# The MLP's normed tiles transposed by DMA instead of by TensorE

### Which function is being tuned?

```python
h = rmsnorm(x, norm1_g) * (1 + sc1) + sh1
m, gla_new, conv_new = mixer(h, ...)          # gated linear attention + short convolution
x = x + g1 * m
h = rmsnorm(x, norm2_g) * (1 + sc2) + sh2     # the normed tiles of the MLP
f = jnp.square(jax.nn.relu(h @ w_up)) @ w_down    # w_up 1024 x 4096, w_down 4096 x 1024
x = x + g2 * f
y = rmsnorm(x, final_g)
```

### What does the change do?

The 17 MLP tiles are no longer transposed by TensorE. SyncE issues one DMA transpose for each tile from xn (SBUF) to h2T (SBUF), and VectorE then applies scale and shift in place in h2T; for the sample tile VectorE multiplies into tmpG and GpSimd adds, as before. The tiles of the mixing sub-layer stay as they were. The waits for a PSUM bank become waits for the DMA (in_T) or for VectorE (h2_ready).

```diff
@@ pe_order @@
-        if k == LAST:
-            yield "T", NT
         yield "r", k
...
-        yield "T", (k + 1 if k < LAST else NT + 1)
+        if k < LAST:
+            yield "T", k + 1
...
         if u < NU:
             yield "up", u
-            for n in norms_in(u):
-                yield "T", n
@@ build_program @@
+        in_T, h2_ready = [sem(f"in_T{i}") for i in range(2)], sem("h2_ready")
+        h2_scaled = sem("h2_scaled")
...
+        def h2_tile(j):
+
+            return h2T[(j // 2) % 2][:, :, (j % 2) * 128:(j % 2 + 1) * 128]
+
+        def transposed(n):
+
+            return in_T[n % 2], 16 * len([m for m in range(NT, n + 1) if m % 2 == n % 2])
+
+        def h2_count(j):
+            return len([m for m in range(j + 1) if m != SPOS])
@@ tensor_program, "up" @@
                         for j in block_tiles(b8):
-                            emptied(("T", NT + j))
+                            pe.wait_ge(h2_ready, h2_count(j))
@@ scalar_program, "sq" @@
+                    elif i >= NT + 2:
+                        act.wait_ge(*transposed(i - 2))
                     elif i > 1:
                         filled(("T", i - 2))
@@ vector_program @@
+                elif what == "T":
+
+                    dve.wait_ge(modpost, 4)
+                    for j in (7,):
+                        emptied(("mod", j))
+                    dve.wait_ge(*transposed(i))
+                    j = i - NT
+                    if j == SPOS:
...
+                        dve.tensor_tensor(out=by_seq(tmpG[:, :]), in0=h2_tile(j).rearrange("p k (s t) -> p k s t", s=16), in1=mod_bc(2),
+                                          op=ALU.mult).then_inc(h2_scaled, 1)
+                    else:
+                        for kc in range(8):
+                            d = dve.tensor_scalar(out=h_dst(i, kc), in0=h_dst(i, kc), scalar1=modT[:, 2, kc, 0:1],
+                                                  scalar2=modT[:, 3, kc, 0:1], op0=ALU.mult, op1=ALU.add)
+                        d.then_inc(h2_ready, 1)
@@ sync_program @@
+            def transpose(n):
+
+                sp.wait_ge(xn_ready, n + 1)
+                if n > NT + 3:
+                    filled(("up", NE * ((n - NT) // 2 - 2) + NE - 1, 1))
+                else:
+                    filled(("o", SPOS))
+                sp.dma_start_transpose(out=h2_tile(n - NT), in_=xn[n % 2][:, :]).then_inc(in_T[n % 2], 16)
...
+                if k == LAST:
+                    transpose(NT)
+                    transpose(NT + 1)
                 if k == NT:
...
             store_x1(LAST)
             load_x(NT + 4)
+            transpose(NT + 2)
+            transpose(NT + 3)
             for j in range(NT):
                 n = NT + j
+                if j % 2 == 0 and n + 4 < 2 * NT:
+                    transpose(n + 4)
                 sp.wait_ge(fin_done, j + 1)
...
                 if n + NX < 2 * NT:
                     load_x(n + NX)
+                if j % 2 == 1 and n + 4 < 2 * NT:
+                    transpose(n + 4)
```

More of the change, by code:

```diff
@@ L180, in bank_uses @@
         if what == "T":
[L181 to L184, removed]
+            use(("T", i), 7)
         elif what == "sel":
@@ L745, in scalar_program @@
                     x = xr[(NT + i) % NX]
-                    filled(("T", max(n for n in range(NT, min(NT + 2 * (i // 2) + 4, 2 * NT)) if n % 2 == 0)))
+                    act.wait_ge(*transposed(max(n for n in range(NT, min(NT + 2 * (i // 2) + 4, 2 * NT)) if n % 2 == 0)))
                     act.wait_ge(y_added, 2 * (i + 1))
@@ L864, in vector_program @@
                                       op0=ALU.mult).then_inc(xn_ready, 1)
-                elif what == "T":
+                elif what == "T" and i < NT:
                     b = U["T", i][0]
[L867 to L871, removed]
+                    dve.wait_ge(modpost, 2)
+                    for j in (1,):
+                        emptied(("mod", j))
@@ L872, in vector_program @@
                     filled(("T", i))
-                    sc, sh = (0, 1) if i < NT else (2, 3)
-                    if i in (SPOS, NT + SPOS):
+                    if i == SPOS:
                         for half in range(2):
                             take_tmp(half)
-                            tmp_read[half] = (mod_s, 1 if i < NT else 2)
-                        dve.tensor_tensor(out=by_seq(tmpG[:, :]), in0=by_seq(pbb[b]), in1=mod_bc(sc), op=ALU.mult).then_inc(free[b], 1)
+                            tmp_read[half] = (mod_s, 1)
+                        dve.tensor_tensor(out=by_seq(tmpG[:, :]), in0=by_seq(pbb[b]), in1=mod_bc(0), op=ALU.mult).then_inc(free[b], 1)
@@ L880, in vector_program @@
                     else:
                         for kc in range(8):
-                            d = dve.tensor_scalar(out=h_dst(i, kc), in0=pbb[b][:, kc * 128:(kc + 1) * 128], scalar1=modT[:, sc, kc, 0:1],
-                                                  scalar2=modT[:, sh, kc, 0:1], op0=ALU.mult, op1=ALU.add)
+                            d = dve.tensor_scalar(out=h_dst(i, kc), in0=pbb[b][:, kc * 128:(kc + 1) * 128], scalar1=modT[:, 0, kc, 0:1],
+                                                  scalar2=modT[:, 1, kc, 0:1], op0=ALU.mult, op1=ALU.add)
@@ L884, in vector_program @@
                         d.then_inc(free[b], 1)
+                elif what == "T":
+                    dve.wait_ge(modpost, 4)
+                    for j in (7,):
+                        emptied(("mod", j))
+                    dve.wait_ge(*transposed(i))
+                    j = i - NT
+                    if j == SPOS:
+                        for half in range(2):
+                            take_tmp(half)
+                            tmp_read[half] = (mod_s, 2)
+                        dve.tensor_tensor(out=by_seq(tmpG[:, :]), in0=h2_tile(j).rearrange("p k (s t) -> p k s t", s=16), in1=mod_bc(2),
[5 more added lines that the diff above has]
+                        d.then_inc(h2_ready, 1)
@@ L1100, in gpsimd_program @@
                 elif what == "T":
-                    emptied(("T", i))
+                    if i == SPOS:
+                        emptied(("T", i))
+                    else:
+                        pool.wait_ge(h2_scaled, 1)
                     if i == SPOS:
```

### What does the profiler show before the change?

One profiled execution on the slowest core, in us unless ns is written; L12 is line 12 of the kernel. 1 busy time (PEld: TensorE's weight loads), 2 busy tenths in 40 slices (PEclk: granted clock), 3 DMA queues, 4 the chain that ended last, 5 costly groups with the idle time before them and its releaser, 6 DMA issues.

```text
span 914.9 us, 19944 instructions; the slowest of 8 cores (907.2 to 914.9 us)
## 1 busy us (share of the span) xinstructions
PE 826.0 (90%) x7386; PEld 575.9 (63%) x7386; DVE 367.3 (40%) x747; ACT 305.2 (33%) x798; POOL 258.3 (28%) x282
## 2 busy tenths in 40 slices
PE   0157799999899999998999999999999999999995
PEld 0135377767566777765656666666666666666663
DVE  0113246545655655663235324253242523434132
ACT  2002245454345645642223223232232222422121
POOL 4111345666556756661102002020010201002021
PEclk9988789999899999999999999999999999999998
DMA  9999416644276292149980202002020110201010
GB/s 174 194 172 173 77 47 194 141 107 117 48 195 141 85 186 82 61 103 178 181 167 24 70 1 93 1 25 70 1 92 1 37 57 1 93 1 47 1 44 28
DMA packets 16983, 80.28 MB, mean 88 GB/s; under 512 B 2020, under 2 KB 2804, under 8 KB 12152
## 3 DMA queue, kind: packets, MB, share of 16 engines
q0 software_dynamic: 5184, 37.78, 24.1%
q1 hardware_dynamic: 11704, 41.21, 13.7%
HBM read 96.65 MB, written 20.12 MB: 128 GB/s over the span
## 4 chain that ended last, share of the span: by engine, by line
PE 86%; DMA 6%; issue 2%; DVE 2%; ACT 2%; POOL 1%; another core or an unknown queue 1%; POOLq 0%; ACTq 0%; DVEq 0%
PE pb L399 54%; PE pb L564 26%; DMA wmix<-w_in_C 4%; DMA wpre<-w_ada 2%; PE pb L433 2%; PE pb L427 1%; PE pb L459 1%; DVE h2T L882 0%; PE pb L478 0%; PE pb L497 0%; PE pb L525 0%; PE pb L491 0%; PE pb L507 0%; PE pb L493 0%
## 5 line engine op out<-in xcount | busy, mean ns | idle before, releaser
L399 PE MATMUL pb<-hT,wmix 128*128 128x128 bf16 (+1 forms) x2312 | 149.4, 227 | 21.0 <-DMA wmix<-w_in_H 4.9
L1211 POOL TENSOR_TENSOR xr<-xr,tmpG 128x512 f32<-128x512 f32 x34 | 42.1, 1269 | 423.1 <-DVE tmpG L1003 423.1
L399 PEld LDWEIGHTS pb<-hT,wmix 128*128 128x128 bf16 (+1 forms) x2312 | 139.2, 101 | 28.9 <-issue 25.7
L399 PE MATMUL pb<-h2T,wpre 128*128 128x256 bf16 (+1 forms) x1152 | 124.8, 267 | 0.1
L399 PE MATMUL pb<-h2T,wmix 128*128 128x256 bf16 (+1 forms) x1152 | 124.8, 267 | 0.0
L399 PEld LDWEIGHTS pb<-h2T,wmix 128*128 128x128 bf16 x1152 | 107.7, 98 | 19.4
L399 PEld LDWEIGHTS pb<-h2T,wpre 128*128 128x128 bf16 x1152 | 107.4, 98 | 18.8 <-issue 0.2
L742 ACT ACTIVATE er<-pb 128x512 f32<-128x512 f32 x68 | 40.6, 597 | 235.1 <-PE pb L399 235.1
L1156 POOL TENSOR_TENSOR xr<-xr,tmpG 128x512 f32<-128x512 f32 x34 | 43.0, 1265 | 122.0 <-DVE tmpG L904 121.8
L742 ACT ACTIVATE u_p<-pb 128x512 f32<-128x512 f32 x68 | 40.6, 597 | 83.5 <-PE pb L399 83.5
L399 PE MATMUL pb<-wmix,hT 128*128 128x512 bf16 x272 | 67.1, 392 | 0.0
(11 more groups left out here) (153 smaller groups left out, 1145.4 us busy)
## 6 DMA issues: line engine op xcount, KB each, us to landing
wpre<-w_ada POOLq DMA_DIRECT2D x12, 1024.0 KB, 12.5
x_spill<-xr SPq DMA_DIRECT2D x17, 512.0 KB, 3.1
xr<-x_spill SPq DMA_DIRECT2D x17, 512.0 KB, 4.0
xr<-xp SPq DMA_DIRECT2D x16, 512.0 KB, 4.0
yp<-xr SPq DMA_DIRECT2D x16, 512.0 KB, 3.5
wpre<-w_up POOLq DMA_DIRECT2D x4, 1024.0 KB, 11.4
wmix<-w_up POOLq DMA_DIRECT2D x4, 1024.0 KB, 20.7
wmix<-w_down POOLq DMA_DIRECT2D x4, 1024.0 KB, 21.7
```

The source lines that it names most:

```text
L399: m = pe.matmul(out, lhsT=lhsT(kc), rhs=rhs(kc), start=(kc == 0), stop=(kc == nk - 1))
L1211: pool.tensor_tensor(out=x[:, half * 512:(half + 1) * 512], in0=x[:, half * 512:(half + 1) * 512], in1=tmpG[:, half * 512:(half + 1) * 512 ...
```

### What were the times without the change?

| | us |
|---|---|
| median of 3 runs (lowest, highest) | 917.33 (916.14, 917.77) |
| profiled execution, its own time | 916.39 |
| span of its slowest core (core 5) | 914.9 |
| PE busy | 826.0 (90%) |
| VectorE, ScalarE, GpSimd busy | 367.3, 305.2, 258.3 |
| chain that ended last: PE, DMA, issue | 86%, 6%, 2% |
| store of x1 (x_spill<-xr, 512 KB), median to landing | 3.1 |
| load of x1 (xr<-x_spill, 512 KB), median to landing | 4.0 |
| DMA share, 420 to 460 us / 520 to 900 us | 1.01 to 1.04 / 0.10 |

### What did the forecast say?

TensorE's work was taken to set the time from 520 us on, with waits for tiles 17 to 20 before. 917.3 - 5.9 + 16.7 + 3 gave about 931 us, range 921 to 948.

### Did it help?

New time over old: 1.0481, so slower.

With the change the kernel takes 960.63 us (959.97 to 961.52, 4 runs) against 916.74 us (915.34 to 917.77, 4 runs) on the same chip: a ratio of 1.0481, 95% interval 1.0462 to 1.0499. It is slower by 43.9 us. The profiled core's span went from 914.9 to 958.4 us.

The account below looks back on a forecast made before the run.

Parts of the forecast that it names:

- The gain of TensorE's 0.45 us for a tile: Each group of eight transposes taken off TensorE frees 0.45 us; from the third block on this is pure gain.
- A landing of 4 us on quiet DMA engines: A DMA transpose was estimated at 4 us from issue to landing, by the medians of 512 KB stores and loads.
- the transpose beside the weight loads: Last mixing tile: tile 18, sent at about 402.2 us, takes 8 us under load and is scaled by 412, not 406.
- the last mixing tile at 3 to 6 us: VectorE's wait for tiles 17 and 18 costs about 6 us; half may be hidden later, so 3 counted.
- much slower transposes: Upper case: transposes of some 10 us each would make the time 945 us.
- the top of the range, 948 us: The upper end of the predicted time, whose range was 921 to 948 us.
- VectorE's fixed order: Last mixing tile: VectorE waits for tiles 17 and 18 ahead of the output gating; 3 us counted.
- The wait at the second MLP block: Tile 19 waits for the last x1 store, tile 20 follows its scaling; block starts 16.7 us late, TensorE idle.
- 5.9: TensorE's gain in us from the 13 transpose groups that go from the third block on.

### Why the direction was right and the size wrong

The main cause of the 43.9 us is one DMA: the transpose of tile 18, one of the two tiles of the first MLP block. It was issued in the last mixing tile, just as six weight loads of 1 MB started, took 41.6 us to land, and TensorE stood still for 41.5 us behind it. The reason is its packets, the pieces in which the engines move a DMA. It moves 256 KB as 1024 packets of 256 bytes, 64 for each of the 16 DMA engines. While the loads ran, their queue and that of the transpose moved packet for packet (671 beside 664 in 30 us), and a packet of a weight load is 8 KB and took 0.76 us on average. The six loads bring 48 such packets to an engine, fewer than 64, so at one packet for one the transpose could not end before all six loads had; by the packet records the last packet of the loads started at 439.96 us and the last of the transpose at 440.75 us. With the loads held back until the tile had landed, the wait was 5.4 us and the kernel took 930.74 us. With the same 256 KB copied in rows of 2 KB, and not transposed, the wait was 12.9 us (932.12 us); with such a plain copy in pieces of 256 bytes it was 41.5 us again (958.49 us).

The Trainium skill, page "DMA: Bandwidth & Descriptors", section "Queues, rings and completion order", says that each DMA engine goes round the queues that have work, at the granularity of a packet of some 9 to 17 descriptors. This trace agrees that they take turns; but by its count, 664 beside 671, a turn was one piece of 256 bytes for one of the loads' pieces, not a group of pieces.

Point by point:

- **The gain of TensorE's 0.45 us for a tile was right.** The blocks in which no weights load any more gave 0.48 us for each tile, and with only the 13 later tiles moved to DMA the kernel was faster, 909.67 us against 915.72, a ratio of 0.9933 (0.9913 to 0.9953).
- **A landing of 4 us on quiet DMA engines was about right.** The median of all 17 was 3.1 us.
- **The step that failed: the transpose beside the weight loads was priced at 8 us, and thus the last mixing tile at 3 to 6 us.** It took 41.6 us, and TensorE waited 41.5 us there. I had sized it by its bytes, from stores and loads of 512 KB, but beside the queue of the loads the number of its packets counted. My bound on "much slower transposes", 10 us each, was wrong by the same step, and so was the top of the range, 948 us.
- **That VectorE's fixed order would hand the delay on was right.** The output gating stands behind the scaling in place, and the mixing output's transpose and all TensorE work behind it waited. But the order alone cost little: with it unchanged and the loads held back, the wait was 5.4 us.
- **The wait at the second MLP block was put at 16.7 us and came to 7.3 us, on another path.** The forecast had the last x1 store, among weight loads, hold back the transpose of tile 19. But the long stall had let the first six loads finish, so SyncE was past that store after 5.2 us (before, 23.7 us), and tile 19 waited for its own normalization, which came in VectorE's order only at 491.99 us. It then met the last four loads itself and took 17.7 us. Right was that tile 20 could only follow behind the scaling of tile 19. With the first loads held back, the store again stood among them (453.03 to 475.78 us), the path was the one forecast, and the wait was 15.4 us. That this kernel's 930.74 us meets the forecast of 931 us so closely is partly luck: the two waits, 5.4 and 15.4 us, were near the forecast 3 and 16.7 us, but TensorE saved 8.2 us in place of 5.9, and the first up-projection units behind the two waits took 5.96 and 5.18 us in place of 3.66, which the forecast did not count.

The terms of the change add up. TensorE's work is less by 17 x 0.48 = 8.2 us; its waits for the gated mixing output rose from 2.7 to 43.8 us, and the 7.3 us at the second block came new: 40.2 us in all. Besides, four groups of matmuls were slow:

```profile
444.40 4.94 PE L406 MATMUL pb<-h2T,wpre 128*128 128x256 bf16 x32
...
463.42 5.32 PE L406 MATMUL pb<-h2T,wpre 128*128 128x256 bf16 x32
...
470.99 5.27 PE L406 MATMUL pb<-wmix,late 128*128 128x512 bf16 x16 [2.25 <-ACT late L736]
...
518.61 5.37 PE L406 MATMUL pb<-h2T,wpre 128*128 128x256 bf16 x32 [7.26 <-DVE h2T L906]
```

These are three up-projection units, which took 3.66 us when undisturbed, and a group of the output projection, which took 3.61 us before. That is 6.3 us more: 46.5 us. The spans differ by 43.5 us; the two profiled executions were already 2.7 us apart, the changed kernel ahead, when the last mixing tile began (x1 store at 394.17 against 396.91 us), so 46.2 us arose from there on.

### What carries over to other kernels?

Price a DMA that runs beside another queue by its packets and not by its bytes alone: here each of its packets waited for one of the other queue's, so 256 KB in 64 packets an engine landed 41.6 us after issue beside loads in 8 KB packets, and the same bytes in 8 packets an engine after 13.0 us. A DMA transpose, which made 256-byte packets, belongs where no bulk load is in flight; there it took 3.1 us and freed TensorE of 0.48 us a tile. When a change pays in the steady stretch, keep the old way for the few tiles that run while weights load: with four of 17 left on TensorE the change was worth 0.7%, with none it cost 4.8%.

### What did the runs show of the hardware that was not expected?

A transpose in SBUF of 128 x 1024 bf16 landed between 3.0 and 41.6 us after issue; with the first weight loads held back, none of the 17 took longer than 5.4 us.

The turns of the queues also fit the last x1 store of the kernel before, which took 23.6 us to land for 512 KB. In those 24 us, 450 to 474 us, its queue and that of the loads moved:

```profile
q0 software_dynamic: 462, 3.34, 82.8%
q1 hardware_dynamic: 415, 1.16, 17.8%
```

Again the counts are near each other; but the 415 also hold the rest of a 128 KB store in 1 KB packets and a 512 KB load. No run here took these apart, so this one is a reading only.

TensorE's granted clock fell while it stood still (us, busy time by engine, then granted clock, DMA share, GB/s, of the kernel after):

```profile
400.00:420.00 20.00, 2.43 (x44) 2.25 (x41) 2.85 (x8) 1.26 (x2) 6.65 (x11) 0.65 1.04 178
420.00:440.00 20.00, 0.00 (x0) 0.00 (x0) 0.00 (x0) 0.00 (x0) 0.00 (x0) 0.50 1.00 184
440.00:460.00 20.00, 16.05 (x128) 12.21 (x129) 10.11 (x23) 6.06 (x20) 3.22 (x3) 0.82 0.12 34
```

It was at 0.50, the lower of its two levels (1.2 GHz of 2.4), through the idle stretch, and the first up-projection unit after it took 4.94 us in place of 3.66, at a granted clock of 0.73. So this stall cost somewhat more than its length. The two slow groups at 463.42 and 470.99 us (granted clock 0.68 in both) came behind waits of only 2.3 us each. In the kernel before, waits as long at the same places were followed by groups of 3.65 and 3.61 us at a granted clock of 1.00. Why the clock was lower there after the change, no run shows.
